# The second mixing pass takes the last chunk first, from what the first pass left in SBUF

**Profiler page.** The page is one execution under the profiler, slowest core; times in us unless marked ns, Lnnn a source line. Parts: engine busy times, 40 slices in busy tenths (PEclk is TensorE's granted clock), DMA queues, the critical chain, the costliest instruction groups (busy, mean ns, idle before and its releaser), DMA issues.

```text
span 2293.7 us, 42667 instructions; the slowest of 8 cores (2280.4 to 2293.7 us)
## 1 busy us (share of the span) xinstructions
PE 2197.1 (96%) x13127; PEld 1278.0 (56%) x13324; DVE 1492.3 (65%) x2098; ACT 1055.4 (46%) x1871; POOL 821.9 (36%) x905
## 2 busy tenths in 40 slices
PE   4999999999998999998999999999999999999998
PEld 3555555555554888885666666644444444444443
DVE  4654256777777788886666666687566675555564
ACT  2652255655563333342455555468788771111111
POOL 0011297756532677763111111200000123444443
PEclk9999999999999999999999999999999999999999
DMA  9978547477866679667555554555656555444442
GB/s 263 258 227 238 163 138 208 127 181 206 206 156 191 183 149 160 132 200 253 168 184 184 184 184 152 186 207 160 169 137 148 184 175 211 182 167 183 166 165 111
DMA packets 128020, 415.53 MB, mean 181 GB/s; under 512 B 11316, under 2 KB 61620, under 8 KB 107448
## 3 DMA queue, kind: packets, MB, share of 16 engines
q1 hardware_dynamic: 104904, 319.45, 42.8%
q0 software_dynamic: 21168, 90.19, 18.1%
q10 hardware_dynamic: 1728, 3.15, 0.4%
HBM read 314.17 MB, written 155.19 MB: 205 GB/s over the span
## 4 chain that ended last, share of the span: by engine, by line
PE 87%; DMA 5%; DVE 3%; issue 3%; ACT 1%; POOL 1%; SPq 0%; DVEq 0%; ACTq 0%; POOLq 0%
PE ps L511 18%; PE ps L633 17%; PE ps L607 16%; PE ps L380 13%; PE ps L253 6%; PE ps L525 4%; PE ps L566 4%; DMA big<-x 3%; PE ps L532 2%; PE ps L447 1%; DMA big<-hTd 1%; PE ps L406 1%; PE ps L421 1%; DMA big<-wsd 1%; PE ps L579 1%
## 5 line engine op out<-in xcount | busy, mean ns | idle before, releaser
L511 PE MATMUL ps<-big 128*128 128x256 bf16 x4144 | 465.2, 273 | 9.4 <-DVE big L1150 4.2
L511 PEld LDWEIGHTS ps<-big 128*128 128x128 bf16 x4144 | 403.5, 98 | 71.1 <-issue 17.8
L607 PE MATMUL ps<-big 128*128 128x512 bf16 x1756 | 386.3, 379 | 5.6 <-DVE big L1599 1.5
L633 PE MATMUL ps<-big 128*128 128x512 bf16 x1756 | 385.4, 379 | 3.9 <-DVE big L1642 1.1
L380 PE MATMUL ps<-big 128*128 128x512 bf16 x1484 | 353.4, 380 | 3.0 <-issue 0.2
L607 PEld LDWEIGHTS ps<-big 128*128 128x128 bf16 x1792 | 174.6, 98 | 216.4 <-issue 7.7
L633 PEld LDWEIGHTS ps<-big 128*128 128x128 bf16 x1792 | 175.2, 98 | 213.9 <-issue 2.9
L380 PEld LDWEIGHTS ps<-big 128*128 128x128 bf16 x1536 | 143.2, 98 | 144.4 <-issue 2.7
L2025 POOL TENSOR_TENSOR big<-big 128x512 bf16<-128x512 f32 x64 | 85.6, 1338 | 352.8 <-DVE big L1208 352.6
L1348 DVE TENSOR_TENSOR big<-ps,big 128x384 f32<-128x384 f32 (+1 forms) x192 | 121.1, 631 | 131.7 <-PE ps L408 131.7
L253 PE MATMUL ps<-big 128*128 128x512 bf16 x748 | 173.6, 386 | 12.4 <-DVE big L1308 4.9
(11 more groups left out here) (187 smaller groups left out, 3265.3 us busy)
## 6 DMA issues: line engine op xcount, KB each, us to landing
big<-x SPq DMA_DIRECT2D x64, 512.0 KB, 7.1
fd<-big SPq DMA_DIRECT2D x128, 256.0 KB, 3.1
big<-fd SPq DMA_DIRECT2D x32, 1024.0 KB, 7.0
big<-wsd SPq DMA_DIRECT2D x34, 896.0 KB, 8.0
big<-hsd SPq DMA_DIRECT2D x15, 1792.0 KB, 14.4
big<-w_ada SPq DMA_DIRECT2D x24, 1024.0 KB, 8.6
wsd<-big POOLq DMA_DIRECT2D x20, 1024.0 KB, 8.5
x1s<-big SPq DMA_DIRECT2D x32, 512.0 KB, 4.6
```

The costliest lines, as they stand in the source:

```text
L511: mm = E.matmul(self.psf(b)[:, s * 256:(s + 1) * 256], lhsT=self.ws[tiles[s]][:, wi, k, :], rhs=h[:, hi, k, :], start=first and s == 0 and ...
L607: mm = E.matmul(self.psf(b), lhsT=self.w1t[q][:, wi, k, c * 128:(c + 1) * 128], rhs=h[hi][:, k, :], start=first and k == 0, stop=k == 3, s ...
L633: mm = E.matmul(self.psf(b), lhsT=rows[:, j, :], rhs=self.w2t[q][:, c, wi, :], start=first and j == 0, stop=j == 15, skip_group_check=True)
```

**Old kernel.**

| what | value |
|---|---|
| time, median of 3 | 2291.86 us (2291.72 to 2328.53) |
| time of the profiled execution | 2295.23 us |
| its span on the slowest core | 2293.7 us (cores 2280.4 to 2293.7 us) |
| TensorE matmul busy | 2197.1 us, 96% |
| VectorE, ScalarE, GpSimd busy | 1492.3, 1055.4, 821.9 us |
| granted TensorE clock, slowest core | 0.995 |
| chain that ended last | PE 87%, DMA 5%, DVE 3%, issue 3% |
| GB/s moved, mean over the span | 181 (DMA queues), 205 (HBM) |
| x row load, 512 KB: issue to landing | 7.1 us (median of 64), 12.9 us (of the 4 from 950 to 1110 us) |
| y load, 1024 KB, same stretch | 10.7 us |

**Task.**

```python
h = rmsnorm(x, g_norm_mix) * (1 + scale1) + shift1
q, k, v, cb, cc, cx, g_a, g_b = split(h @ w_in)
y_attn = dilated_window_attention(q, k, v) @ w_branch_attn     # o_attn is 512 wide
u = causal_short_conv(cc * cx, conv_w)                         # 3 taps along the rows
y_conv = (cb * u) @ w_branch_conv                              # cb * u is the kernel's y
merged = sigmoid(g_a + ba) * y_attn + sigmoid(g_b + bb) * y_conv
x = x + gate1 * (merged @ w_out)
h2 = rmsnorm(x, g_norm_mlp) * (1 + scale2) + shift2
x = x + gate2 * (relu(h2 @ w_mlp_in) ** 2 @ w_mlp_out)
return rmsnorm(x, g_norm_final)
```

**Patch.** The second pass runs over chunks 7, 0, 1, ..., 6. For the first of them h is already in `h7[3]` (the place of `h7[0]`) and y in `yT`, so neither is loaded, and chunk 7 of y is not stored. Pieces 4 and 5 of w_out are asked for before the first pass ends. Pieces 2 and 3 use the places of pieces 0 and 1, and come after 6 and 7. Rows 0 and 1 of x use the places that rows 2 and 3 had, and the other way round; for the first chunk rows 2 and 3 are loaded once its last convolution product is done. The scalings of w_out on VectorE come one quad sooner, and the first two sums in `dve_wo` come before branch 5. The result is written to its rows at the end of the kernel.

```diff
-        self.wof = [f32(k, D) for k in (196, 200, 180, 184, 64, 68, 64, 68)]
-        self.xt = [f32(k, D) for k in (180, 184, 196, 200)]
+        self.wof = [f32(k, D) for k in (196, 200, 196, 200, 64, 68, 64, 68)]
+        self.xt = [f32(k, D) for k in (196, 200, 180, 184)]
...
-        return self.h7[t % 2 ^ 1] if q < NQ else self.h7[2 + t % 2]
+        return self.h7[t % 2 ^ 1] if q < NQ else self.h7[3 - t % 2]
+    def chunk(self, t):
+        return (t + 7) % 8
...
-            if q >= NQ and q % 4 == NQ % 4:
-                E.wait_ge(self.sem('h7_%d' % (t % 2)), (64, 48)[t % 2] + 16 * (t // 2 + 1))
+            if q > NQ and q % 4 == NQ % 4:
+                E.wait_ge(self.sem('h7_%d' % (t % 2 ^ 1)), (48, 64)[t % 2] + 16 * ((t + 1) // 2))
...
-        if f == 0:
-            E.wait_ge(self.sem('yTc'), 16 * (t + 1))
+        if f == 0 and t:
+            E.wait_ge(self.sem('yTc'), 16 * t)
+        elif f == 0:
+            E.wait_ge(self.sem('y'), 56)
+        y = self.yTc if t else self.yT
...
-                    if t == 0 and i == 2:
-                        self.wo_scale(E, 4, 'wod')
-                        self.wo_scale(E, 5, 'wod')
+                    if t == 0:
+                        for k in (2 * i + 2, 2 * i + 3):
+                            self.wo_scale(E, k, 'wod')
...
             self.dve_c12(E, q + 3)
+            if t == 0:
+                self.dve_wo(E, 0)
+                self.dve_wo(E, 1)
             for f in range(5, 8):
                 self.dve_branch(E, t, f)
-                if t == 0:
-                    if f == 5:
-                        self.wo_scale(E, 6, 'wod')
-                        self.wo_scale(E, 7, 'wod')
-                    for m in ((0,), (1,), (2, 3))[f - 5]:
-                        self.dve_wo(E, m)
+                if t == 0 and f == 5:
+                    self.dve_wo(E, 2)
+                    self.dve_wo(E, 3)
...
-                self.wait_full(E, ('P3', 'q', 37))
-                self.sp_h7(E, 0, 2)
...
-                self.wait_full(E, ('P3', 'q', 40))
-                E.wait_ge(sem('zl'), 27)
-                E.wait_ge(sem('zh'), 27)
-                self.sp_y(E, 0)
                 self.wait_full(E, ('P3', 'q', 41))
                 E.wait_ge(sem('od'), 64)
                 self.sp_oT(E, 0)
                 self.sp_ws(E, 15)
+                for k in (4, 5):
+                    self.sp_wo(E, k)
             E.wait_ge(sem('y'), 8 * t)
-            E.dma_start(out=io['yd'][t], in_=self.yT).then_inc(sem('yd'), 16)
+            if t < 7:
+                E.dma_start(out=io['yd'][t], in_=self.yT).then_inc(sem('yd'), 16)
...
             if t == 0:
-                for k in (4, 5):
+                for k in (6, 7, 2, 3):
                     self.sp_wo(E, k)
-                E.wait_ge(sem('yd'), 128)
-                for k in (2, 3, 6, 7):
-                    self.sp_wo(E, k)
-                self.sp_h7(E, 1, 3)
+                self.sp_h7(E, self.chunk(1), 2)
...
-                self.wait_full(E, ('yc', t, 7))
+                if t:
+                    self.wait_full(E, ('yc', t, 7))
+                else:
+                    E.wait_ge(sem('zl'), 27)
+                    E.wait_ge(sem('zh'), 27)
                 self.sp_y(E, t + 1)
...
         if k >= 6:
             E.wait_ge(self.sem('wod'), 2 * k - 10)
+        if k in (2, 3):
+            E.wait_ge(self.sem('wos'), 2 * k - 2)
...
             if t:
                 E.wait_ge(self.sem('x1s%d' % i), 16 * t)
+            elif i < 2:
+                E.wait_ge(self.sem('wos'), 2 * i + 6)
             else:
-                E.wait_ge(self.sem('wos'), 2 * ((i + 2) % 4) + 2)
-            r = t * 512 + i * 128
+                self.wait_full(E, ('yc', 0, 7))
+            r = self.chunk(t) * 512 + i * 128
...
-                E.dma_start(out=io['out'][q * 128:(q + 1) * 128, :], in_=self.xo[q % 4]).then_inc(sem('out%d' % (g % 2)), 16)
+                p = (q + 28) % 32
+                E.dma_start(out=io['out'][p * 128:(p + 1) * 128, :], in_=self.xo[q % 4]).then_inc(sem('out%d' % (g % 2)), 16)
```

More of the change, by code:

```diff
@@ L73, in dram @@
                                 ('hTd', [128, 8, 512], BF16), ('h2d', [8, 128, 8, 512], BF16),
-                                ('hsd', [8, 128, 7, 4, 256], BF16), ('wsd', [20, 128, 8, 4, 128], BF16), ('yd', [8, 128, 8, 512], BF16),
+                                ('hsd', [8, 128, 7, 4, 256], BF16), ('wsd', [20, 128, 8, 4, 128], BF16), ('yd', [7, 128, 8, 512], BF16),
                                 ('vd', [N_HEADS, 128, 32, 128], BF16), ('od', [4, 128, S], BF16),
@@ L167, in sbuf @@
         self.g1b = [f32(130, 512), f32(74, 512)]
-        self.wof = [f32(k, D) for k in (196, 200, 180, 184, 64, 68, 64, 68)]
-        self.xt = [f32(k, D) for k in (180, 184, 196, 200)]
-        self.xn = [bf16(k, 2 * D).rearrange('p (h n) -> p h n', h=2)[:, :, 0:512] for k in (180, 184, 196, 200)]
+        self.wof = [f32(k, D) for k in (196, 200, 196, 200, 64, 68, 64, 68)]
+        self.xt = [f32(k, D) for k in (196, 200, 180, 184)]
+        self.xn = [bf16(k, 2 * D).rearrange('p (h n) -> p h n', h=2)[:, :, 0:512] for k in (196, 200, 180, 184)]
         self.wtile = [(p, n, k) for (p, n), k in zip(PAIRS, (18, 32, 4, 46, 76, 90, 104, 118))]
@@ L524, in pe_branch @@
         for k in range(8):
-            mm = E.matmul(self.psf(b), lhsT=w[:, 4 + k, c], rhs=self.yTc[:, k, :], start=k == 0, stop=k == 7)
+            mm = E.matmul(self.psf(b), lhsT=w[:, 4 + k, c], rhs=y[:, k, :], start=k == 0, stop=k == 7)
         mm.then_inc(self.full[b], 1)
@@ L1411, in wo_scale @@
         if k < 4:
-            E.wait_ge(self.sem('xt%d' % ((k + 2) % 4)), 144)
+            E.wait_ge(self.sem('xt%d' % (k % 2)), 144 + 16 * (k // 2))
         else:
@@ L1456, in dve_mrg_sum, with rows_at @@
             E.tensor_tensor(out=t4, in0=b21, in1=t2, op=ALU.subtract).then_inc(done, 1)
+    def rows_at(self, row, t):
+        return (160 if row < 2 else 128) + 16 * (t + 1)
     def dve_out(self, E, t, n):
@@ L1463, in dve_out @@
             for r in (row, row + 1):
-                E.wait_ge(self.sem('xt%d' % r), 144 + 16 * (t + 1))
+                E.wait_ge(self.sem('xt%d' % r), self.rows_at(r, t))
         if name == 'P5' and t == 7:
-            E.wait_ge(self.sem('xt%d' % row), 144 + 16 * (t + 1))
+            E.wait_ge(self.sem('xt%d' % row), self.rows_at(row, t))
         b = self.wait_full(E, ('o', t, name, i))
@@ L2171, in sp @@
                     self.wait_full(E, ('P3', 'q', NQ + 4 * t + 3))
-                    self.sp_h7(E, t + 2, 2 + t % 2)
-                self.wait_full(E, ('yc', t, 7))
+                    self.sp_h7(E, self.chunk(t + 2), 3 - t % 2)
+                if t:
[3 more added lines that the diff above has]
+                    E.wait_ge(sem('zh'), 27)
                 self.sp_y(E, t + 1)
@@ L2270, in sp_y @@
     def sp_y(self, E, t):
-        if t == 0:
+        if t == 1:
             E.wait_ge(self.sem('yd'), 112)
-        E.dma_start(out=self.yTc, in_=self.io['yd'][t]).then_inc(self.sem('yTc'), 16)
+        E.dma_start(out=self.yTc, in_=self.io['yd'][self.chunk(t)]).then_inc(self.sem('yTc'), 16)
     def sp_oT(self, E, t):
-        E.dma_start(out=self.oTc, in_=self.io['od'][:, :, t * 512:(t + 1) * 512].rearrange('j p t -> p j t')
+        c = self.chunk(t)
+        E.dma_start(out=self.oTc, in_=self.io['od'][:, :, c * 512:(c + 1) * 512].rearrange('j p t -> p j t')
                     ).then_inc(self.sem('oTc'), 16)
@@ L2283, in sp_wo @@
             E.wait_ge(self.sem('wod'), 2 * k - 10)
+        if k in (2, 3):
+            E.wait_ge(self.sem('wos'), 2 * k - 2)
         E.dma_start(out=self.wof[k], in_=self.io['w_out'][:, k, :]
-                    ).then_inc(self.sem('xt%d' % ((k + 2) % 4) if k < 4 else 'wof'), 16)
+                    ).then_inc(self.sem('xt%d' % (k % 2) if k < 4 else 'wof'), 16)
     def sp_x(self, E, t):
```

**Predicted.** TensorE was taken to bound the kernel, at the seam as elsewhere. The terms 2.7 + 1.8 + 2 - 0.5 = 6 us, off 2291.9 us, gave 2286 us, between 2279 and 2294, with chance 0.98 for within 2%.

**Effect.** About level: a run takes 0.31% less time than it did.

The kernel took 2283.94 us (median of 8 runs) against 2291.57 us before (8 runs): ratio 0.9969, interval 0.9957 to 0.9981. Measured again later beside the kernel before (9 and 19 executions), the ratio was 0.9979 (0.9969 to 0.9988). Ratios, intervals and the medians given with the experiments leave out executions in which one die or both ran at a clearly lower granted clock.

The account below looks back on a forecast made before the run.

Parts of the forecast that it names:

- The ceiling: At the seam of the two mixing passes: idleness of 5.7 us and lost clock of 5.2 us, overlapping, can give 6 to 11 us.
- The wait for gate weights: TensorE's 2.7 us wait at the seam, for weights issued behind the convolution store, was expected gone: 2.7 us gained.
- The reason given: At the seam, 1 MB of store, 1 MB of y and 1.8 MB of h7 leave the queue, 1 MB of w_out enters.
- The merge wait: TensorE's 3.5 us wait at the seam, behind four w_out scalings (3.56 us) on VectorE, was counted half gone: 1.8 us.
- The fear behind the halving: w_out chunks 2 and 3 wait for buffers GpSimd must drain, and VectorE waits for them sooner; so 1.8 us counted.
- The clock: At the seam, less idleness was to keep the granted clock up for part of the time: 2 us gained.
- The late loads of rows 2 and 3 of x: Asked for after the first chunk's last convolution product; 12.9 us loads against 9 to 10 us of products: 0.5 us lost.
- The way to a slower kernel: Chained w_out loads hold VectorE and late x rows hold output sums, 3 to 4 us each, clock down again: 2297 us.

**Why the prediction was right.**

The kernel got faster because two waits of TensorE at the seam of the mixing passes went away, for the merge (3.1 us on most cores) and for gate weights (1.1 us as the mean of the cores), and with them the lowered clock. Each wait came back when its part of the change was taken out. The time from the first branch product to the first MLP product ("the passage") fell from 471.8 to 465.2 us as the mean of the cores (6.6 us), and the time by 7.6 us in the first measurement and 4.4 us in a second. Predicted were 6 us, 2286 us.

That the sum came so near is in part luck. As the mean of the cores the gain was 1.1 us for gate weights, 3.1 us for the merge, and 2.4 us left for the clock and small waits, where the prediction had 2.7, 1.8, 2 and -0.5 us: too much for the first and too little for the second nearly cancel. Step by step:

- The ceiling, read as 6 to 11 us from the idleness and clock of two stretches on the slowest core. That core's passage gained 475.7 - 465.4 = 10.3 us, nearly all of it. But the rows show one core: the others gained 5.2 to 8.4 us, as their wait for gate weights was 0 to 2.2 us instead of 2.7 us, and their clock lost less.
- The wait for gate weights, 2.7 us, to vanish. It did, on every core. The reason given (3.8 MB less in a crowded queue) was too broad. With only the 1 MB store of y put back, ahead of the weights with 1.5 MB of other loads between, seven of eight cores waited again, up to 3.2 us, and the passage rose to 468.2 us; with the loads of y and h put back as well it was 468.6 us. The two loads, 2.8 MB, are worth 0.4 us, which these runs can't tell from none: the cores alone lie 4 us apart in either.
- The merge wait, 3.5 us, counted half as gone. This is the mis-sized term: all of it went, 3.1 us on most cores. With VectorE's old order put back (and pieces 2 and 3 asked for ahead of 6 and 7, as before) the passage was 470.2 us, the wait 3.1 us again on most cores. The fear behind the halving was that VectorE waits for chained w_out loads, pieces 2 and 3. No wait for those shows. It waited for pieces 6 and 7, by 0.5 to 1.8 us over the cores, and TensorE's longest wait for VectorE there was 0.9 us.
- The clock, 2 us back. One such wait brought one stretch of 20 us at 0.91, 0.09 x 20 = 1.8 us of full speed, on all eight cores of the kernel with VectorE's old order.
- The late loads of rows 2 and 3 of x, 0.5 us lost. Nothing was: the four loads of x at the seam landed in 3.5 to 7.4 us over the cores, where they had taken 8.2 to 14.7 us before, and no wait on them shows.
- The way to a slower kernel, through VectorE held by w_out loads. It didn't happen, but it lies close: with pieces 4 and 5 of w_out asked for at their old place, VectorE waited 11.95 us, TensorE 2.4 to 5.6 us, and the kernel took 1.0005 (0.9996 to 1.0015) of the time before.

The parts don't add up, each needs the other. VectorE's new order and the early request in the kernel before gave a passage of 468.9 us (2.9 less than before). The relief (no load of y and h, no store of y) with VectorE's old order gave 470.2 us (1.6 less), with the early request kept. Together they gave 465.2 us (6.6 less): w_out asked for early without the relief brings waits of up to 4.2 us for gate weights.

**What to carry to other kernels.**

At a seam between stages, list what is issued on one queue just ahead of the load that TensorE will wait for next: a store of 1 MB just ahead cost about 3 us, loads of 2.8 MB issued in the quads before it 0.4 us, within the scatter. Whether a load in the store's place would cost as much was not run. If work is moved ahead on an engine that also does other work, move its loads ahead with it, or the wait only changes its name: with the loads left behind VectorE waited 11.95 us for them, and TensorE for VectorE. A stall of TensorE of some 3 us cost its length here and, mostly, 1.8 us of clock behind it; read stalls on all cores, not on the slowest alone.

**What the runs showed of the hardware that was not expected.**

The clock did not fall behind each stall, and the loss did not grow steadily with the stall's length. With VectorE's new order and the early request in the kernel before, stalls of 2.3 to 4.2 us on five cores came with a stretch of 20 us at 0.91, while three cores with several stalls of up to 1.1 us each kept 1.00. But before the change core 6 had stalls of 1.8 and 2.9 us and stayed at 1.00. With pieces 4 and 5 of w_out asked for late, two cores whose longest stalls were 2.4 and 2.5 us kept 1.00 as well; stalls of 4.9 and 5.2 us came with 0.83, but those of 4.7 and 5.6 us on two other cores with 0.91. With the store put back, one core with a longest stall of 2.2 us had a stretch at 0.91.

A store of 1 MB made the loads behind it late twice: SyncE issued them 1 to 2 us later, and the later of the two took 2 to 3 us longer to land (14.1 us as the mean of the cores against 11.3 and, measured again, 11.4 us).
